# Ordering the last 24 V rows of a PEER layer by tile, with nine of the last twelve summed on TensorE

### What does this kernel compute?

```python
def layer_norm(x, g, b):
    return (_normalize(x) * g + b).astype(x.dtype)
...
    def block(args):
        hb, ib, gb = args
        act = jax.nn.gelu(jnp.einsum('td,tkd->tk', hb, p['peer_u'][ib]))
        return jnp.einsum('tk,tkd->td', act * gb, p['peer_v'][ib])
...
    ffn = peer_ffn(modulate(h, sh2, sc2), p)
    h = layer_norm(DEEPNORM_ALPHA * h + gt2 * ffn, p['ln2_g'], p['ln2_b'])
```

### Which lines change?

The part by tiles grows from 8 rows a tile to 12. The rows that TensorE adds are now 224, 225, 228 and 229, the even rows 232 to 242 of tile 0, and rows 247 to 255 of tile 1; VectorE adds 244, 245 and 246 of tile 1. The step that merged the two engines' sums before gating is split: VectorE gates its own sum and adds it to the residual, then gates TensorE's sum out of PSUM and adds that. For tile 1 the first part stands behind row 246, ahead of tile 0's store.

```diff
--- before.py
+++ after.py
@@ -2069,9 +2069,9 @@
             else:
                 engine.wait_ge(dot_v, dve_rows(j))
 
-        V_LAST = 8
+        V_LAST = 12
         EARLY_AT = {ROWS - 28: (0, 0), ROWS - 25: (0, 1), ROWS - 22: (1, 0), ROWS - 19: (1, 1)}
-        V_BY_PE = [k for k in range(ROWS - 4 * V_LAST, ROWS) if (k % 4 < 2 if k < ROWS - 2 * V_LAST else k % 2 == 0)]
+        V_BY_PE = [k for k in range(ROWS - 32, ROWS - V_LAST) if (k % 4 < 2 if k < ROWS - 2 * V_LAST else k % 2 == 0)] + list(range(ROWS - V_LAST + 3, ROWS))
 
         def v_pair(k):
 
@@ -2621,17 +2621,26 @@
                     v.wait_ge(st, n)
                     c.inc(nc.vector.bn_stats(stats[:, t, k, :], h_last[:, t, cols]))
 
-                def finish_late_columns(t):
+                def gate_late_columns(t, part):
+
+                    rows = acc[:, t, :].rearrange("p (a b) -> p a b", b=CH)
+                    late = h_last[:, t, HALF_D:D].rearrange("p (a b) -> p a b", b=CH)
+                    gate2 = gt2[:, HALF_D:D].rearrange("p (a b) -> p a b", b=CH)
                     last = ROWS - 1 if t else ROWS - V_LAST - 1
-                    late = acc[:, t, :].rearrange("p (a b) -> p a b", b=CH)
                     v.wait_ge(acc_v, v_by_dve(last))
-                    v.wait_ge(rows_pe, v_by_pe(last))
-                    n = c.inc(nc.vector.tensor_tensor(late, late, ps[:, 4 + 2 * t:6 + 2 * t, :], ALU.add))
+                    if part == 0:
+                        v.wait_ge(last_in, 64)
+                        n = c.inc(nc.vector.tensor_tensor(rows, rows, gate2, ALU.mult))
+                        v.wait_ge(st, n)
+                        n = c.inc(nc.vector.scalar_tensor_tensor(late, late, ALPHA, rows, ALU.mult, ALU.add))
+                    else:
+                        v.wait_ge(rows_pe, v_by_pe(last))
+                        n = c.inc(nc.vector.tensor_tensor(rows, gate2, ps[:, 4 + 2 * t:6 + 2 * t, :], ALU.mult))
+                        v.wait_ge(st, n)
+                        n = c.inc(nc.vector.tensor_tensor(late, late, rows, ALU.add))
                     v.wait_ge(st, n)
-                    n = c.inc(nc.vector.tensor_tensor(acc[:, t, :], acc[:, t, :], gt2[:, HALF_D:D], ALU.mult))
-                    v.wait_ge(st, n)
-                    n = c.inc(nc.vector.scalar_tensor_tensor(h_last[:, t, HALF_D:D], h_last[:, t, HALF_D:D], ALPHA, acc[:, t, :], ALU.mult, ALU.add))
-                    v.wait_ge(st, n)
+
+                def last_moments(t):
                     for k in range(2, 4):
                         n = c.inc(nc.vector.bn_stats(stats[:, t, k, :], h_last[:, t, k * CH:(k + 1) * CH]))
                     v.wait_ge(st, n)
@@ -2707,12 +2716,16 @@
                     if k in EARLY_AT:
                         finish_early_columns(*EARLY_AT[k])
                     if k == ROWS - V_LAST - 1:
-                        finish_late_columns(0)
-                    if k == ROWS - V_LAST + 1:
+                        gate_late_columns(0, 0)
+                        gate_late_columns(0, 1)
+                        last_moments(0)
+                    if k == ROWS - V_LAST:
                         last_norm(0)
-                    if k == ROWS - V_LAST + 3:
-                        last_store(0)
-                finish_late_columns(1)
+                    if k == ROWS - V_LAST + 2:
+                        gate_late_columns(1, 0)
+                last_store(0)
+                gate_late_columns(1, 1)
+                last_moments(1)
                 last_norm(1)
                 last_store(1)
```

### Where does the old version spend its time?

The page is one execution under the profiler, slowest core; times in us unless marked ns, Lnnn a source line. Parts: engine busy times, 40 slices in busy tenths (PEclk is TensorE's granted clock), DMA queues, the critical chain, the costliest instruction groups (busy, mean ns, idle before and its releaser), DMA issues. The chain is left out here.

```text
span 3439.3 us, 36161 instructions
## 1 busy us (share of the span) xinstructions
PE 3180.5 (92%) x12755; PEld 2025.8 (59%) x12790; DVE 2065.9 (60%) x3590; ACT 659.6 (19%) x1176; POOL 996.8 (29%) x618
## 2 busy tenths in 40 slices
PE   6999999999999999999999999888667778999995
PEld 2467666675758576777644444566666667444442
DVE  6544444444434343566665534678889997665667
ACT  2312122121212121211100001223224445000000
POOL 0011112020202011200000001455666661775775
PEclk8999999999999999999999999999889999999999
DMA  9764555545453536555454486999999994999997
GB/s 359 276 238 165 198 187 183 198 163 215 157 218 140 226 133 237 187 190 189 173 200 171 173 324 236 376 400 370 388 402 406 409 404 188 381 420 421 419 420 308
DMA packets 176746, 932.82 MB, mean 271 GB/s; under 512 B 24105, under 2 KB 38122, under 8 KB 94698
## 3 DMA queue, kind: packets, MB, share of 16 engines
q1 hardware_dynamic: 90778, 496.69, 38.6%
q0 software_dynamic: 73728, 402.69, 29.0%
q10 hardware_dynamic: 12112, 31.79, 2.4%
HBM read 908.81 MB, written 22.28 MB: 271 GB/s over the span
## 5 line engine op out<-in xcount | busy, mean ns | idle before, releaser
L1079 PE MATMUL ps<-mT,ring 128*128 128x256 f32 (+1 forms) x4096 | 1168.9, 446 | 1.1 <-PEq L216 1.1
L1079 PEld LDWEIGHTS ps<-mT,ring 128*128 128x128 f32 x4096 | 774.9, 190 | 388.1 <-issue 318.3
L2222 POOL DMA_INDIRECT u_rows<-in_peer_u_dram,expert_indices x172 | 271.4, 1578 | 260.0 <-PE ps L2788 87.5
L2541 DVE CUSTOM_DVE_ANT_0 u_rows<-u_rows,yhy 128x2048 f32<-128x2048 f32 x130 | 294.1, 2287 | 57.0 <-DMA u_rows<-in_peer_u_dram,expert_indices 44.5
L2796 PE MATMUL ps<-mT,turned_rows 128*128 128x128 f32 x2016 | 293.5, 299 | 14.3 <-ACT turned_rows L2300 14.2
L711 POOL TENSOR_TENSOR dd<-mask_f,dt_g 128x1024 f32<-128x1024 f32 x16 | 30.4, 1897 | 933.0 <-DVE dt_g L981 932.4
L2796 PEld LDWEIGHTS ps<-mT,turned_rows 128*128 128x128 f32 x2016 | 272.4, 211 | 29.2 <-issue 26.5
L871 DVE SCALAR_TENSOR_TENSOR conv<-ps,tap_g,conv 128x510 f32<-128x510 f32 (+1 forms) x48 | 33.8, 704 | 338.7 <-ACT conv L732 338.7
L2300 ACT COPY turned_rows<-ps 128x512 f32<-128x512 f32 x252 | 143.7, 587 | 416.0 <-PE ps L2788 415.8
L2235 POOL DMA_INDIRECT scores<-in_v_rest_dram,expert_indices x128 | 178.4, 1394 | 131.8 <-PE ps L2839 49.5
L2611 DVE SCALAR_TENSOR_TENSOR turned_rows<-scores,expert_gate,turned_rows 128x1024 f32<-128x1024 f32 x118 | 151.7, 1288 | 91.2 <-DMA scores<-in_v_rest_dram,expert_indices 90.9
(11 more groups left out here) (409 smaller groups left out, 4427.0 us busy)
## 6 DMA issues: line engine op xcount, KB each, us to landing
ring<-in_w_stream_dram SPq DMA_DIRECT2D x160, 1024.0 KB, 4.9
ada_tiles<-in_w_ada_dram SPq DMA_DIRECT2D x64, 1024.0 KB, 6.7
yhy<-in_v_dense_dram SPq DMA_DIRECT2D x128, 512.0 KB, 6.5
ring<-in_w_mix_dram SPq DMA_DIRECT2D x48, 1024.0 KB, 4.8
ring<-in_w_mod_dram SPq DMA_DIRECT2D x32, 1024.0 KB, 10.8
ring<-in_w_out_dram SPq DMA_DIRECT2D x32, 1024.0 KB, 6.9
rows<-cum_rows_scratch SPq DMA_DIRECT2D x16, 1536.0 KB, 13.0
ring<-in_w_q_dram SPq DMA_DIRECT2D x12, 1024.0 KB, 9.5
```

The source lines that it names most:

```text
L1079: mm = nc.tensor.matmul(ps[:, k % 4, 0:n], m.ring[:, slot, kt * P:(kt + 1) * P], m.mT[:, kt, 0:n], start=(kt == 0), stop=(kt == KT - 1))
L2222: nc.gpsimd.indirect_dma_start(u_slot[j % NU], None, d.peer_u, bass.IndirectOffsetOnAxis(ap=eidx[:, j:j + 1], axis=0)).then_inc(u_in[j % N ...
L2541: nc.vector.tensor_tensor_reduce(out=u_slot[j % NU], in0=u_slot[j % NU], in1=h2[:, t, :], scale=1.0, scalar=0.0, op0=ALU.mult, op1=ALU.add ...
```

### How long did it take before?

| | |
|---|---|
| median of 3 runs | 3439.13 us (3436.4 to 3443.51) |
| profiled execution | 3441.32 us, span 3439.3 us |
| TensorE busy | 3180.5 us (92%) |
| VectorE busy | 2065.9 us (60%) |
| GpSimd busy | 996.8 us (29%) |
| ScalarE busy | 659.6 us (19%) |
| DMA, 3360 to 3380 us | 420 GB/s |
| DMA, 3400 to 3410 us | 353 GB/s |
| DMA, 3410 to 3420 us | 220 GB/s |

### What happened to the run time?

About level: a run takes 0.26% more time than it did.

The changed kernel is slower: 3448.7 us median (3440.8 to 3456.78, 22 runs) against 3439.65 us (3435.06 to 3447.26, 22 runs) for the kernel before. The ratio is 1.0026, with a 95% interval of 1.0018 to 1.0035, so some 9 us in 3440.

A forecast was written before the change was run, and what follows sets the result against it. The prediction took VectorE's chain in the last 45 us to set the finish: merge 7.6 us later, less 1.2 us, gives +6.4 us; with clock and gather allowances +8 us in all, so 3447 us, range 3443 to 3451.

The forecast's parts named there:

- the mechanism that it named: In the tail, the last diagonal waits for row 251, delaying tile 0's root, then row 245's add and row 253's gather.
- Row 247 landing: Start of TensorE's run of tile 1 rows: row 247 was to land near 3405.8 us.
- Five rows at 1.95 us until row 251 is summed: Rows 247 to 251 on TensorE, 1.95 us each, were to end at 3415.6 us.
- the second gap: TensorE idle from about 3417.5 us until row 253 comes at 3425.9 us; its clock could fall to 0.50.
- Diagonal, table load and root: ScalarE's last diagonal, a table load of 1.28 us and tile 0's root were to be done at 3417.5 us.
- Root to the end of row 245's add: On VectorE, about 1.8 us of small steps and one add, so row 245 is taken at about 3420.6 us.
- Gather, at least 5.3 us from issue: Row 253's gather into row 245's slot, at the trace's quickest 5.3 us, was to land at 3425.9 us.
- Three rows: TensorE's last three rows, 1.95 us each, were to end at 3431.8 us; half clock could add up to 5.9 us.
- The merge one pass shorter: Behind the last row, one of three VectorE merge passes of 1.22 us is dropped, a gain of 1.2 us.
- +6.4 us: Sum of the tail's terms: merge starting 7.6 us later than before, less 1.2 us for the dropped pass.
- the 1.6 us put on top: Allowance for half clock in the last three rows, partly offset by a sooner gather and recovering clock: +8 us in all.
- a way not to be slower: Late gathers in about 3 us, TensorE at full clock, merge near 3428.5 us: 3442 us, within 0.2%; chance of same 0.34.

### Why was the prediction right, and where its sum was off?

It was right in direction and size: 3447 us was forecast, 3448.7 us was measured, and the mechanism that it named is the main cause. That mechanism runs through a wait. In the changed kernel tile 0's square root stands in ScalarE's order behind the diagonal of row 255, which may be made only when TensorE has summed row 251. VectorE, inside tile 0's norm, waits 8.37 us for that root, adds rows 245 and 246 late, and so frees the slots for rows 253 and 254 late. TensorE then stood 9.04 us before row 253.

Two runs show it. With the root left late and only rows 245 and 246 added ahead of the norm, the ratio to the kernel before was 1.0003 (0.9992 to 1.0014), against 1.0026 (1.0018 to 1.0035) for the changed kernel, although VectorE still waited 5.89 us for the root. The tail, counted from VectorE's add of row 243 to the end, went from 49.75 to 40.8 us there, against 40.0 us before the change. With only the root moved ahead of the waiting diagonals the tail was 41.4 us; its times agree less closely, with a ratio of 1.0014 (1.0003 to 1.0025). So most of the cost was neither TensorE's nine rows, which both kernels kept, nor VectorE's waiting itself, which with the rows added first put off the merge by at most 1.8 us: it was that two row adds which free slots for gathers stood behind the wait.

The Trainium skill, in "PSUM — Partial Sum Buffer" under "Engine vs sequencer instructions", says that the queues of ScalarE, VectorE and GpSimd are strictly first in, first out. The trace agrees: tile 0's variance was ready at 3404.8 us and its root was computed at 3416.37, 0.02 us of issue and a 1.28 us table load behind the last diagonal.

Step by step, what the prediction put into its sum, from the start of row 243's add:

- Row 247 landing 6.5 us after it: measured 6.5 us.
- Five rows at 1.95 us until row 251 is summed, 9.75 us: measured 11.5 us. This term was too small. The prediction looked for the clock's fall only in the second gap; TensorE had also been idle for 6.04 us before row 247, its granted clock was 0.50 there, and three rows took 8.00 us, against 5.31 us for the next three at full clock. In a trace with extra products on TensorE that kept the clock at 1.00, the root came 2.4 us earlier.
- Diagonal, table load and root, 1.9 us: measured 1.9 us.
- Root to the end of row 245's add, 3.1 us: measured 3.1 us. From there to GpSimd's issue 0.8 us passed, which the sum left out.
- Gather, at least 5.3 us from issue: 4.74 us, with no other transfer under way at its issue (DMA share 0.00 from 3413 us to 3421 us); sooner, as the prediction allowed for.
- Three rows, 5.85 us at full clock and up to 11.7 at half: measured 7.17 us, the first at half clock (3.72 us); the clock was back at 1.00 during the next. That clock cost little, though: with the extra products, at full clock, these rows took 7.7 us, because row 254 came 3.6 us behind row 253.
- The merge one pass shorter, 1.2 us: from the merge's start to the end of the span the changed kernel took 13.76 us, against 15.11 before, 1.35 us less.

The merge began 11.1 us later than before (36.0 against 24.9 us after row 243's add), the shorter end gives 1.35 us back, and the tail is 9.7 us longer.

That the total came so near is in part luck. The terms gave +6.4 us; the 1.6 us put on top, for a clock at half speed that might cost up to 5.9 us and a gather that might land sooner, were a judgement and not a sum. They stood for 0.9 us of what was measured (1.3 us in the last three rows, less 0.4 us in the gather), and helped to cover the 2.5 us that the sum missed in the five rows and before GpSimd's issue.

The prediction also named a way not to be slower: gathers that land in about 3 us and TensorE at full clock, with the merge at 3428.5 us. Neither came: the gather took 4.74 us, and the first row ran at half clock. Its sum was also 1 us low: 3 us and three rows at 1.95 us from row 245 at 3420.6 give 3429.5 us, and a time of 3443 us in place of 3442.

What the prediction counted as gain, the shorter merge, is worth 1.35 us in the trace, and neither the kernel with the root taken early nor that with rows 245 and 246 added first is faster than the kernel before. With the root taken early, the last gather came to use 7.1 us after issue, beside tile 0's store. With rows 245 and 246 added first, VectorE's own queue, with norm, first gating and store ahead of the merge, ended last. There TensorE's last row was done 25.1 us after row 243's add, and the merge of the kernel before began at 24.9 us: by that trace even a root in time would have left nothing to gain but the shorter merge. A kernel with both changes was not run.

That the store slows those gathers is read from landing times, and no run isolates it. The trace with rows 245 and 246 added first supports it: its last gather met no store, and the DMA engines were idle again 5.0 us after its issue. But its gathers were also issued further apart there (2.3 us between the last two, against 1.3 us with the root early).

### What carries over to other kernels?

When an engine's list grows or its order changes, look at what stands behind it: tile 0's square root had always stood behind the diagonals, but before the change the last of them was made 6.3 us ahead of the variance that the root needs, and after it 9.9 us behind. That wait went through VectorE's row adds to the slots of the gathers. An operation that frees a buffer belongs ahead of one that may wait for another engine. And where rows go to two engines in long runs and not in turns, one engine stands idle during the other's run: rows 243 to 246 were VectorE's, TensorE did nothing for 6.04 us and entered its run of nine at half clock.

### What was not expected of the hardware?

- Between a row's last use on VectorE and GpSimd's next gather 0.8 us passed (row 245 done at 3419.7 us, issue at 3420.50).
- A float32 product of 512 columns appeared as two products on TensorE, 0.44 us each at full clock (18 in 7.96 us for 9 written, in the first run with extra products).
- From issue to the start of their use by TensorE, late gathers took 4.9 us where no other transfer was under way when they were issued (row 253 of the changed kernel), but 7.1 us (row 255 with the root taken early) and 6.6 us (row 254 with fewer extra products) while tile 0's store was under way.
